# 34 expert rows per pass summed by VectorE, eight row groups behind each layer 1 chain, and an earlier first top-k

## The chip, the cores and the metric

The kernel runs on one core of one Trainium2 chip, in one launch. The metric is the device time in microseconds (us). Three runs of the kernel before gave 2399.25, 2401.9 and 2403.44 us. All arithmetic is float32, or float32r pairs in the first block.

## What is computed

The input is 256 tokens of width 1024. A first transformer block (one layer: mLSTM and attention mixer, then a gated feed-forward) is followed by a second block of two layers. Each of those layers has a mixer, a cross attention to 256 memory tokens, and an expert layer called PEER. The expert layer is what this case is about:

```
def block(start):                      # 128 tokens
    q = (xb @ wq).reshape(128, 8, 2, 128)
    s = einsum('thpd,hpnd->thpn', q, sub_keys)
    s1, i1 = top_k(s[:, :, 0], 16)
    s2, i2 = top_k(s[:, :, 1], 16)
    cand = s1[..., :, None] + s2[..., None, :]      # 256 per head
    top, pos = top_k(cand, 16)                      # 8 heads x 16 = 128 experts a token
    g = softmax(top)
    act = gelu(einsum('td,ted->te', xb, u[eid]))
    return einsum('te,ted->td', g * act, v[eid])
```

Each token picks 128 experts of 16384. For each it needs one row u (1024 numbers) for a dot product with its own activation, and one row v (1024 numbers) that is added with the weight g * gelu(dot).

## The kernel before, in words

Tokens lie on the 128 partitions, so 256 tokens are two token tiles, t = 0 and 1. Two layers times two tiles give four **passes** over expert rows, c = 0 to 3: (layer 0, t 0), (layer 0, t 1), (layer 1, t 0), (layer 1, t 1). A pass has SEL = 128 rows. "Row j" is the j-th expert of every token: one indirect DMA of GpSimd (line 749) gathers u and v, 8 KB per partition, 1 MiB in all, into one of RING = 8 slots (three in the arena, three in rows_b, two in rows_c). The rows are numbered n = 128 c + j over all passes.

A **group** is two rows (GROUP = 2), so a pass has 64 groups. The work of a group is:

- `dots(g)` on VectorE: one scalar_tensor_tensor of 128x1024 per row (line 2338), which multiplies u with H of the tile and accumulates, then three tiny instructions, the last of which signals dots_ready.
- `row_weights(g)` on ScalarE: a tanh, one Identity per row (line 1516) that gives the weight column p_w, and one Copy per row (line 1522) that makes a 128x128 diagonal matrix of that column.
- `weigh(g)` on TensorE: two float32 matmuls per row (line 883), diagonal times v, that accumulate 2 x 512 columns in two PSUM banks held for the pass. Each row increments rows_done. GpSimd issues row n only when rows_done says that row n - 8 was used, and only when the list of experts of its quarter of the pass is there (eid_ready).

After the last group, `add_rows(c)` on VectorE adds the two banks to X (line 2380).

The order is written out by hand. Pass 0 runs beside work of layer 0 (`joint`). Pass 1 runs beside the layer 1 **chain** of tile 0 (c = 2: `odd`, `cross`, `queries`), pass 2 beside the chain of tile 1 (c = 3), and pass 3 beside nothing. On each of the three engines the chain has calls `feed()`, each a place where the next group of the current pass is done; TensorE does weigh one place behind (its first group is done in `lead`). TensorE has 64 such calls in a chain, of which 63 find a group, so nothing is left for `drain()`, which does what remains of the pass. `dense` does one weight tile of 2 MB in four parts, with a feed after the second and the fourth part. The chain's weights come through the SP queue into six buffers of 512 KB.

The end of a chain, `queries`, makes the scores for the next pass in four quarters of two heads. On TensorE a quarter is a dense tile `p_q` and a small product `p_s`. ScalarE copies p_s into one buffer; from the second quarter on it first waits for lists_ready, that VectorE has read the quarter before. On VectorE `top_lists` finds the best 16 of each list (lines 2571 to 2587), `top_heads` the best 16 sums of two lists (it begins with the 128x512 sum to p_cand), `top_keys` the expert numbers (it ends with the write to p_eid), and `top_gates` the softmax. After a chain come, on VectorE, the rest of the pass, `lead` (the first group of the next pass), add_rows of the pass that ended, one feed, and norm1 of the next chain. LISTS_AT and HEADS_AT say beside which group of a pass the later quarters' steps run; `dots` calls them: heads at g = key - 1, keys at key + 1, gates at key + 3.

Eight masks-and-decays "levels" of the mixer (`odd`, lines 1158, 1171, 2441) stand beside VectorE's groups 14 to 21 of a pass.

Of the kernel before, what the change touches and what calls it, by code (L numbers as in the profile page):

```python
# [24 lines left out]
ALU = mybir.AluOpType  # L25
# [42 lines left out]
LISTS_AT = {2: (0, 1), 14: (0, 2), 22: (0, 3), 30: (1, 0), 38: (1, 1), 46: (1, 2), 54: (1, 3)}  # L68
HEADS_AT = [{g + 4: job for g, job in LISTS_AT.items()}, {}]
HEADS_AT += [{PK * (n - 1) + 3: (c, n) for n in range(1, PH // 2)} for c in (2, 3)]  # L70

# [248 lines left out]
def build(nc, io):  # L320
# [7 lines left out]
    with ExitStack() as ctx:  # L328
# [113 lines left out]
        p_qT, p_s = area(13840, 4, P), area(13328, 4, NK)  # L442
# [122 lines left out]
        def row_of(c, j):  # L565

            n = c * SEL + j
            return n, n % RING, n // RING

# [96 lines left out]
        def _(po):  # L666
# [88 lines left out]
        def _(pe):  # L755
# [120 lines left out]
            def weigh(g):  # L876

                c = at[0]
                for j in range(g * GROUP, (g + 1) * GROUP):
                    n, slot, turn = row_of(c, j)  # L880
                    pe.wait_ge(S_("diag_ready"), n + 1)
                    for b in range(2):
                        mm = pe.matmul(banks[:, plan.bank(f"p_v{c}", b), :], diag[:, n % DIAGS, :],  # L883
                                       rows[slot][:, D + b * BLK:D + (b + 1) * BLK], start=j == 0, stop=j == SEL - 1)
                    mm.then_inc(rows_done, 1)
# [25 lines left out]
            def dense(stage, i, blocks):  # L911
# [224 lines left out]
            def odd(c, t):  # L1136
# [116 lines left out]
                for i in range(2):  # L1253
                    dense(f"o_out.{c}", i, wide)

            def cross(c, t):
# [14 lines left out]
                feed()  # L1271
# [25 lines left out]
                for i in range(2):  # L1297
                    dense(f"x_o.{c}", i, wide)

            def queries(c, t):  # L1300

                turn_norm(c, 9, t)
                for n in range(PH // 2):
                    dense(f"p_q{n}.{c}", 0, blocks4)
# [139 lines left out]
        def _(act):  # L1444
# [64 lines left out]
            def row_weights(g):  # L1509
# [5 lines left out]
                for j in range(g * GROUP, (g + 1) * GROUP):  # L1515
                    step(act.activation(p_w[:, j:j + 1], p_tanh[:, j:j + 1], ACT.Identity, scale=p_half[:, j:j + 1],  # L1516
                                        bias=p_half[:, j:j + 1]))
                for j in range(g * GROUP, (g + 1) * GROUP):
                    n = row_of(c, j)[0]
                    if n >= DIAGS:  # L1520
                        act.wait_ge(rows_done, n - DIAGS + 1)
                    act.activation(diag[:, n % DIAGS, :], ident, ACT.Copy, scale=p_w[:, j:j + 1])\  # L1522
# [161 lines left out]
            def odd(c, t):  # L1684
# [7 lines left out]
                act.wait_ge(S_("lists_ready"), (PH // 2) * c)  # L1692
# [29 lines left out]

                decay(0)
# [48 lines left out]
                feed(4)  # L1772

            def cross(c, t):
# [12 lines left out]
                feed(2)  # L1787
# [5 lines left out]
                feed(4)  # L1793
# [79 lines left out]
            def queries(c, t):  # L1873
# [35 lines left out]
        def _(v):  # L1909
# [420 lines left out]
            def dots(g):  # L2330
# [15 lines left out]
                stt(p_poly[:, e], p_poly[:, e], 1.0, a, ALU.add, ALU.mult, "dots_ready")  # L2346
                work = p_work[CHAINS[min(c + 1, 3)][0]]
# [4 lines left out]
                if c == 0 and g in LISTS_AT:  # L2352
                    top_lists(*LISTS_AT[g])
# [20 lines left out]
            def add_rows(c):  # L2374

                t = CHAINS[c][1]
                v.wait_ge(rows_done, (c + 1) * SEL)
# [21 lines left out]
            def odd(c, t):  # L2399
# [4 lines left out]
                if c == 3:  # L2404
                    top_lists(2, 3)
# [109 lines left out]
                feed(6)  # L2515
                add_half(f"o_out.{c}", 0, t)
                feed(2)
                add_half(f"o_out.{c}", 1, t)

            def cross(c, t):  # L2520
# [5 lines left out]
                feed(3)  # L2526
                for g in range(2):
                    take_weighted(f"x_pv.{c}", g, H[:, t, g * BLK:(g + 1) * BLK], stat(272 + 2 * g, 2), XDH)
                feed(4)
                add_half(f"x_o.{c}", 0, t)  # L2530
                feed(2)
# [50 lines left out]
            def top_lists(c, n):  # L2582

                after(v, f"p_s{n}.{c}")
                b0, src, work = 4 * n, j_s[c][n] if c < 2 else p_s, p_work[c // 2]
# [49 lines left out]
            def queries(c, t):  # L2635
# [3 lines left out]
                for n in range(PH // 2 - 1):  # L2639
                    top_lists(c, n)  # L2640
                    feed()
                    if n == 0:
                        top_heads(c, 0, p_work[1])
                        top_keys(c, 0, p_work[1])
                    elif n == 1:
                        top_gates(c, 0)
                    feed()
# [15 lines left out]
            top_lists(3, 3)  # L2663
# [133 lines left out]
```

## Time and profile before

| | |
|---|---|
| median of three runs | 2401.9 us |
| the profiled execution, its own time | 2405.05 us |
| its span | 2403.2 us |
| granted TensorE clock, mean | 0.965 |
| TensorE, VectorE, ScalarE, GpSimd busy | 88%, 59%, 33%, 41% |
| bytes moved by the DMA engines | 777.37 MB |
| issues of expert rows | 512, of 1 MiB |
| issues of weights | 408, of 512 KB |

A busy share is an average over the whole span. The span has quite different parts: up to about 812 us no expert rows move; pass 0 ends at about 1171, pass 1 at about 1592, pass 2 at about 2040, and pass 3 runs to the end. These bounds are the issues of rows 128, 256 and 384. The profile's table of time windows shows for any stretch the busy time of each engine, the granted clock, the busy share of the 16 DMA engines and the GB/s; that is the view to read here.

### The profile page before, as it was taken

The page shows a single profiled execution, that of the slowest core. Times are in us where ns is not written, and L with a number is a line of the kernel's source. Part 1 is how long each engine was busy: PE and PEld are TensorE (multiplying, and loading weights), DVE is VectorE, ACT ScalarE, POOL GpSimd, SP SyncE. Part 2 cuts the span into 40 slices and gives each one's busy share as a digit, 9 for nine tenths or more (in the row PEclk, how much of TensorE's full clock was granted, in tenths as well). Part 3 has the DMA queues.
Part 4 walks back from the last instruction along what each step waited for, and adds up shares of the span by engine and source line. Part 5 has one row for each costly group of instructions (what it writes and reads, how often), then busy time and mean ns, then how long its engine had stood idle before and what let it go on. Part 6 is the DMA issues. An engine that isn't in the chain of part 4 may idle for free.

```text
span 2403.2 us, 25499 instructions
## 1 busy us (share of the span) xinstructions
PE 2110.4 (88%) x8646; PEld 1328.2 (55%) x8646; DVE 1410.0 (59%) x3661; ACT 795.7 (33%) x1837; POOL 988.1 (41%) x693
## 2 busy tenths in 40 slices
PE   6999979998989899998798999998989998787776
PEld 3855759987867655533245645464565555433322
DVE  5654141115341578888767664577587656867755
ACT  2322234344312233333333243323434332233332
POOL 2721547788721234344433233323323333344442
PEclk8999989999999999999999999999999999899999
DMA  8445444445442699999999999999989999799997
GB/s 326 177 169 190 167 149 160 166 173 193 172 149 79 251 423 422 423 407 402 420 421 419 385 419 420 421 387 367 421 356 400 412 421 414 293 403 414 422 425 300
DMA packets 139762, 777.37 MB, mean 323 GB/s; under 512 B 15512, under 2 KB 17688, under 8 KB 73072
## 3 DMA queue, kind: packets, MB, share of 16 engines
q0 software_dynamic: 75792, 547.25, 55.4%
q1 hardware_dynamic: 63696, 228.44, 25.8%
q8 instruction: 68, 1.11, 0.2%
q14 instruction: 62, 0.51, 0.1%
q10 hardware_dynamic: 144, 0.05, 0.0%
HBM read 774.62 MB, written 1.06 MB: 323 GB/s over the span
## 4 chain that ended last, share of the span: by engine, by line
PE 49%; DVE 23%; DMA 20%; ACT 4%; issue 2%; POOL 2%; SPq 0%; DVEq 0%; ACTq 0%; POOLq 0%
PE banks L795 16%; PE banks L883 15%; DMA rows_c<-in_uv,p_eid 8%; DMA rows_b<-in_uv,p_eid 6%; PE banks L920 6%; DMA W<-in_weights 3%; DVE rows_b L2338 3%; PE banks L1095 2%; DVE arena L2338 2%; DMA arena<-in_uv,p_eid 2%; PE banks L957 2%; DVE arena L1913 2%; DVE rows_c L2338 2%; ACT arena L1516 2%; PE banks L1322 1%
## 5 line engine op out<-in xcount | busy, mean ns | idle before, releaser
L699 POOL TENSOR_TENSOR W_lo<-W,W_hi 128x1024 fp32r<-128x1024 f32 x160 | 392.4, 2459 | 190.5 <-ACT W_hi L1463 189.6
L883 PE MATMUL banks<-arena 128*128 128x512 f32 x768 | 370.4, 621 | 90.3 <-ACT arena L1522 90.1
L749 POOL DMA_INDIRECT arena<-in_uv,p_eid x192 | 221.3, 1153 | 528.0 <-PE banks L883 422.7
L883 PE MATMUL banks<-rows_b,arena 128*128 128x512 f32 x768 | 358.3, 605 | 45.5 <-ACT arena L1522 45.5
L1514 ACT ACTIVATE arena<-arena 128x2 f32<-128x2 f32 x256 | 52.0, 203 | 827.5 <-DVE arena L1919 826.5
L749 POOL DMA_INDIRECT rows_b<-in_uv,p_eid x192 | 216.5, 1128 | 253.1 <-PE banks L883 237.9
L2338 DVE SCALAR_TENSOR_TENSOR rows_b<-rows_b,H 128x1024 f32<-128x1024 f32 x192 | 232.8, 1224 | 138.0 <-DMA rows_b<-in_uv,p_eid 136.7
L2338 DVE SCALAR_TENSOR_TENSOR arena<-arena,H 128x1024 f32<-128x1024 f32 x192 | 232.7, 1224 | 110.9 <-DMA arena<-in_uv,p_eid 108.1
L883 PEld LDWEIGHTS banks<-arena 128*128 128x128 f32 x768 | 144.1, 197 | 273.9 <-issue 153.1
L883 PE MATMUL banks<-rows_c,arena 128*128 128x512 f32 x512 | 245.7, 625 | 46.3 <-ACT arena L1522 46.2
L1463 ACT ACTIVATE W_hi<-W 128x1024 fp32r<-128x1024 f32 x160 | 168.3, 1058 | 321.3 <-PE banks L795 220.7
L883 PEld LDWEIGHTS banks<-rows_b,arena 128*128 128x128 f32 x768 | 144.7, 193 | 232.5 <-issue 162.8
L749 POOL DMA_INDIRECT rows_c<-in_uv,p_eid x128 | 148.4, 1159 | 274.8 <-PE banks L883 270.8
L2338 DVE SCALAR_TENSOR_TENSOR rows_c<-rows_c,H 128x1024 f32<-128x1024 f32 x128 | 154.6, 1225 | 84.7 <-DMA rows_c<-in_uv,p_eid 83.4
L1516 ACT ACTIVATE arena<-arena 128x1 f32<-128x1 f32 x512 | 197.9, 387 | 17.3
L795 PE MATMUL banks<-HT_hi,W_hi 128*128 128x256 f32 x640 | 185.4, 290 | 19.6 <-POOL W_lo L699 16.6
L883 PEld LDWEIGHTS banks<-rows_c,arena 128*128 128x128 f32 x512 | 98.4, 200 | 171.9 <-issue 103.9
L795 PE MATMUL banks<-HT_hi,W_lo 128*128 128x256 f32 x640 | 184.2, 288 | 0.0
L795 PE MATMUL banks<-HT_lo,W_hi 128*128 128x256 f32 x640 | 184.0, 287 | 0.0
L1522 ACT ACTIVATE arena<-const,arena 128x128 f32<-128x128 f32 x512 | 177.6, 394 | 8.2
L920 PEld LDWEIGHTS banks<-arena,W 128*128 128x128 f32 x1312 | 153.4, 193 | 23.1 <-issue 15.3
L920 PE MATMUL banks<-arena,W 128*128 128x128 f32 x1312 | 156.2, 276 | 8.1 <-DMA W<-in_weights 6.1
(297 smaller groups left out, 3021.1 us busy)
## 6 DMA issues: line engine op xcount, KB each, us to landing
W<-in_weights SPq DMA_DIRECT2D x408, 512.0 KB, 4.9
gain<-in_rows SPq DMA_DIRECT2D x7, 512.0 KB, 14.2
gain<-in_rows POOLq DMA_DIRECT2D x6, 512.0 KB, 5.0
arena<-in_keys SPq DMA_DIRECT2D x3, 1024.0 KB, 10.1
arena<-in_uv,p_eid POOLq DMA_INDIRECT x192, 11.8
rows_b<-in_uv,p_eid POOLq DMA_INDIRECT x192, 12.5
arena<-in_rows POOLq DMA_DIRECT2D x1, 2048.0 KB, 13.3
rows_c<-in_uv,p_eid POOLq DMA_INDIRECT x128, 11.8
```

What stands on the lines that cost most here:

```text
L699: po.tensor_tensor(W_lo[:, slot, :], W[:, (PARTS * n + part) % RAW_RING, :], W_hi[:, slot, :].bitcast(F32), ALU.subtract).then_inc(S_("lo_ ...
L749: po.indirect_dma_start(rows[slot], None, io[f"uv{l}"], bass.IndirectOffsetOnAxis(ap=p_eid[:, t, j:j + 1], axis=0))\
L795: mm = pe.matmul(bank[:, out], x if stationary else y, y if stationary else x, start=start, stop=last)
L883: mm = pe.matmul(banks[:, plan.bank(f"p_v{c}", b), :], diag[:, n % DIAGS, :], rows[slot][:, D + b * BLK:D + (b + 1) * BLK], start=j == 0, ...
L920: mm = pe.matmul(bank[:, out], x if stationary else y, y if stationary else x, start=part + b + j == 0, stop=part == PARTS - 1 and b == le ...
L957: mm = pe.matmul(bank, c_rep[:, k, :], w[:, j, :], start=(k == 0), stop=(k == KD - 1))
L1095: mm = pe.matmul(banks[:, plan.bank("down", 2 * c + t), :], x[:, k, t * P:(t + 1) * P], w[:, c * BLK:(c + 1) * BLK], start=(i + part + m = ...
L1463: act.activation(W_hi[:, q % SPLIT_RING, :], wait_landed(act, n, part), ACT.Copy).then_inc(S_("hi_made"), 1)
L1514: step(act.activation(p_tanh[:, e], p_poly[:, e], ACT.Tanh, scale=0.7978845608028654))
L1516: step(act.activation(p_w[:, j:j + 1], p_tanh[:, j:j + 1], ACT.Identity, scale=p_half[:, j:j + 1], bias=p_half[:, j:j + 1]))
L1522: act.activation(diag[:, n % DIAGS, :], ident, ACT.Copy, scale=p_w[:, j:j + 1])\
L2338: v.scalar_tensor_tensor(out=u, in0=u, scalar=1.0, in1=H[:, t, :], op0=ALU.mult, op1=ALU.mult, accum_out=p_act[:, j:j + 1]).then_inc(S_("r ...
```

## The change

1. **34 rows on VectorE.** In passes 1 and 2 the second row of each group 3 to 12 and 34 to 57 (34 rows a pass) is no longer weighed by TensorE: no diagonal, no matmuls. VectorE adds it to X, weight times v plus X, in one scalar_tensor_tensor of 128x1024, after the dots of the group that follows. It first waits for weight_ready from ScalarE. It signals row_added, on which GpSimd waits before it issues into that slot. X of the pass's tile isn't touched by the chain beside it, which works on the other tile.
2. **Places dropped.** Nine feeds per chain go on each engine: the second feed of the dense tiles o_out (2), x_o (2) and p_q (4), and one after x_s. One of TensorE's 64 calls found no group before, so eight groups (56 to 63) are now left for drain.
3. **First quarter first.** In `queries` VectorE does lists, heads and keys of quarter 0 back to back. The lists of quarters 1 to 3 move from the chain's end to the next pass (groups 1, 6, 9 of pass 2; 1, 14, 28 of pass 3), and the heads steps there move from keys 3, 19, 35 to 4, 26, 38 (pass 2) and 4, 18, 32 (pass 3). The scores have a buffer for each quarter, so ScalarE's waits on lists_ready between quarters go; one wait moves from before o_ik to before the first decay, since the new buffers share the place of the decays.

```diff
+LISTS_AT = [{2: (0, 1), ...}, {},
+            {1: (2, 1), 6: (2, 2), 9: (2, 3)}, {1: (3, 1), 14: (3, 2), 28: (3, 3)}]
+HEADS_AT = [{...}, {}, {4: (2, 1), 26: (2, 2), 38: (2, 3)}, {4: (3, 1), 18: (3, 2), 32: (3, 3)}]
+ADDED_IN = [(), (*range(3, 13), *range(34, 58)), (*range(3, 13), *range(34, 58)), ()]
-        p_qT, p_s = area(13840, 4, P), area(13328, 4, NK)
+        p_qT, p_s = area(13840, 4, P), [area(9744 + 512 * n, 4, NK) for n in range(PH // 2)]
+        def on_vector(n):
+            return n % GROUP == 1 and n % SEL // GROUP in ADDED_IN[n // SEL]
+        def added(n):
+            return sum(on_vector(m) for m in range(n))
...
-                    if n >= RING:
-                        po.wait_ge(rows_done, n - RING + 1)
+                    if n >= RING and on_vector(n - RING):
+                        po.wait_ge(S_("row_added"), added(n - RING + 1))
+                    elif n >= RING:
+                        po.wait_ge(rows_done, n - RING + 1 - added(n - RING + 1))
...
-            def dense(stage, i, blocks):
+            def dense(stage, i, blocks, hooks=(1, 3)):
...
-                    if part % 2:
+                    if part in hooks:
                         feed()
...
-                    feed()
-                    if n:
-                        act.wait_ge(S_("lists_ready"), (PH // 2) * c + n)
-                    take(p_s, f"p_s{n}.{c}")
+                    take(p_s[n], f"p_s{n}.{c}")
...
+                if g and on_vector(row_of(c, g * GROUP - 1)[0]):
+                    j = g * GROUP - 1
+                    n, slot, turn = row_of(c, j)
+                    v.wait_ge(S_("weight_ready"), added(n + 1))
+                    stt(X[:, t, :], rows[slot][:, D:2 * D], p_w[:, j:j + 1], X[:, t, :], ALU.mult, ALU.add, "row_added")
...
-                for n in range(PH // 2 - 1):
-                    top_lists(c, n)
-                    feed()
-                    if n == 0:
-                        top_heads(c, 0, p_work[1])
-                        top_keys(c, 0, p_work[1])
-                    elif n == 1:
-                        top_gates(c, 0)
-                    feed()
+                top_lists(c, 0)
+                top_heads(c, 0, p_work[1])
+                top_keys(c, 0, p_work[1])
+                feed()
+                top_gates(c, 0)
+                feed()
```

## Rows read from the trace of the kernel before

**Rows 1.** The page, 40 slices of 60 us and the two large DMA queues.

```profile
DMA  8445444445442699999999999999989999799997
GB/s 326 177 169 190 167 149 160 166 173 193 172 149 79 251 423 422 423 407 402 420 421 419 385 419 420 421 387 367 421 356 400 412 421 414 293 403 414 422 425 300
...
q0 software_dynamic: 75792, 547.25, 55.4%
q1 hardware_dynamic: 63696, 228.44, 25.8%
```

**Rows 2.** Time windows from row 128 on: length, engines' busy us, clock, DMA share, GB/s.

```profile
1171.00:1312.00 141.00, 125.27 (x431) 65.35 (x430) 93.62 (x221) 51.72 (x135) 51.73 (x46) 1.00 1.01 422
1312.00:1332.00 20.00, 18.50 (x96) 12.39 (x95) 18.75 (x37) 7.16 (x21) 6.30 (x6) 1.00 0.98 376
...
1348.00:1364.00 16.00, 16.00 (x85) 11.56 (x84) 14.76 (x52) 4.90 (x14) 3.74 (x4) 0.89 0.92 338
...
1600.00:1656.00 56.00, 46.52 (x207) 29.39 (x206) 47.33 (x178) 16.42 (x45) 16.84 (x14) 0.90 0.90 333
1656.00:1742.00 86.00, 85.57 (x309) 47.05 (x308) 52.33 (x128) 33.63 (x84) 30.50 (x27) 1.00 1.02 421
1742.00:1780.00 38.00, 31.88 (x157) 20.92 (x156) 35.59 (x88) 10.85 (x32) 9.34 (x9) 0.96 0.83 320
...
1840.00:1872.00 32.00, 30.00 (x119) 17.09 (x119) 23.87 (x68) 11.94 (x32) 12.22 (x11) 0.99 0.96 360
...
2040.00:2084.00 44.00, 35.53 (x154) 22.41 (x155) 36.70 (x161) 13.94 (x38) 12.70 (x12) 0.88 0.67 250
2084.00:2116.00 32.00, 24.27 (x49) 10.02 (x48) 26.91 (x74) 10.14 (x31) 13.99 (x12) 0.89 0.94 367
2116.00:2384.00 268.00, 202.94 (x432) 79.44 (x430) 171.69 (x438) 89.12 (x269) 125.64 (x105) 0.98 1.01 422
2384.00:2403.20 19.20, 7.40 (x16) 2.88 (x16) 7.42 (x22) 4.16 (x11) 0.00 (x0) 0.83 0.09 38
```

**Rows 3.** Timeline of GpSimd at both pass ends: last gather, first gather of the next pass.

```profile
1581.13 1.74 POOL L749 DMA_INDIRECT rows_c<-in_uv,p_eid  x1 [0.78 <-PE banks L883]
1592.17 1.80 POOL L749 DMA_INDIRECT arena<-in_uv,p_eid  x1 [9.30 <-DVE p_eid L1919]
...
2028.67 1.74 POOL L749 DMA_INDIRECT rows_c<-in_uv,p_eid  x1 [0.78 <-PE banks L883]
2039.70 1.80 POOL L749 DMA_INDIRECT arena<-in_uv,p_eid  x1 [9.29 <-DVE p_eid L1919]
```

**Rows 4.** Timeline of VectorE at the first pass end: quarter 0's heads, keys; quarter 1's lists.

```profile
1582.56 0.69 DVE L1913 TENSOR_TENSOR p_cand<-small 128x512 f32<-128x512 f32 x1
...
1591.71 0.19 DVE L1919 SCALAR_TENSOR_TENSOR p_eid<-p_i 128x32 uint32<-128x32 f32 x1
...
1597.22 0.87 DVE L2571 MAX8 small<-arena 128x8 f32<-128x128 f32 x4 [2.44 <-ACT arena L1556]
...
1602.10 0.20 DVE L2587 CAST small<-p_idx 128x64 f32<-128x64 uint32 x1
...
1612.18 0.87 DVE L2571 MAX8 small<-arena 128x8 f32<-128x128 f32 x4 [3.49 <-ACT arena L1556]
```

**Rows 5.** Timeline of VectorE: a heads step that begins inside the levels of pass 2.

```profile
1742.79 0.69 DVE L1913 TENSOR_TENSOR p_cand<-small 128x512 f32<-128x512 f32 x1
```

**Rows 6.** Timeline of TensorE: a group weighed without a wait, one after a wait.

```profile
1577.26 3.60 PE L883 MATMUL banks<-rows_c,arena 128*128 128x512 f32 x8
1580.70 3.73 PE L920 MATMUL banks<-arena,W 128*128 128x128 f32 x32
...
1755.03 5.40 PE L883 MATMUL banks<-rows_c,arena 128*128 128x512 f32 x8 [3.85 <-ACT arena L1522]
```

**Rows 7.** Groups of VectorE instructions by line, 1171 to 2384 us: busy, mean ns | idle before.

```profile
L2338 DVE SCALAR_TENSOR_TENSOR rows_b<-rows_b,H 128x1024 f32<-128x1024 f32 x147 | 178.2, 1224 | 105.9 <-DMA rows_b<-in_uv,p_eid 105.0
```

**Rows 8.** Line 749, gathers into rows_b over the span: minimum, median, maximum ns.

```profile
L749 POOL DMA_INDIRECT rows_b<-in_uv,p_eid x192: 932/937/1978, 818.4 to 2369.5; - x192
```

More of the change, by code:

```diff
@@ L65 @@
 CHAINS = [(l, t) for l in range(2) for t in range(2)]
-LISTS_AT = {2: (0, 1), 14: (0, 2), 22: (0, 3), 30: (1, 0), 38: (1, 1), 46: (1, 2), 54: (1, 3)}
-HEADS_AT = [{g + 4: job for g, job in LISTS_AT.items()}, {}]
-HEADS_AT += [{PK * (n - 1) + 3: (c, n) for n in range(1, PH // 2)} for c in (2, 3)]
+LISTS_AT = [{2: (0, 1), 14: (0, 2), 22: (0, 3), 30: (1, 0), 38: (1, 1), 46: (1, 2), 54: (1, 3)}, {},
+            {1: (2, 1), 6: (2, 2), 9: (2, 3)}, {1: (3, 1), 14: (3, 2), 28: (3, 3)}]
+HEADS_AT = [{g + 4: job for g, job in LISTS_AT[0].items()}, {}, {4: (2, 1), 26: (2, 2), 38: (2, 3)}, {4: (3, 1), 18: (3, 2), 32: (3, 3)}]
+ADDED_IN = [(), (*range(3, 13), *range(34, 58)), (*range(3, 13), *range(34, 58)), ()]
 COLS = {}
@@ L880, in weigh @@
                     n, slot, turn = row_of(c, j)
-                    pe.wait_ge(S_("diag_ready"), n + 1)
+                    if on_vector(n):
+                        continue
+                    m = n - added(n)
+                    pe.wait_ge(S_("diag_ready"), m + 1)
                     for b in range(2):
-                        mm = pe.matmul(banks[:, plan.bank(f"p_v{c}", b), :], diag[:, n % DIAGS, :],
+                        mm = pe.matmul(banks[:, plan.bank(f"p_v{c}", b), :], diag[:, m % DIAGS, :],
                                        rows[slot][:, D + b * BLK:D + (b + 1) * BLK], start=j == 0, stop=j == SEL - 1)
@@ L1253, in odd @@
                 for i in range(2):
-                    dense(f"o_out.{c}", i, wide)
+                    dense(f"o_out.{c}", i, wide, (1,))
             def cross(c, t):
@@ L1297, in cross @@
                 for i in range(2):
-                    dense(f"x_o.{c}", i, wide)
+                    dense(f"x_o.{c}", i, wide, (1,))
             def queries(c, t):
@@ L1303, in queries @@
                 for n in range(PH // 2):
-                    dense(f"p_q{n}.{c}", 0, blocks4)
+                    dense(f"p_q{n}.{c}", 0, blocks4, (1,))
                     if n == 0:
@@ L1516, in row_weights @@
                     step(act.activation(p_w[:, j:j + 1], p_tanh[:, j:j + 1], ACT.Identity, scale=p_half[:, j:j + 1],
-                                        bias=p_half[:, j:j + 1]))
+                                        bias=p_half[:, j:j + 1]), "weight_ready" if on_vector(row_of(c, j)[0]) else None)
                 for j in range(g * GROUP, (g + 1) * GROUP):
                     n = row_of(c, j)[0]
-                    if n >= DIAGS:
-                        act.wait_ge(rows_done, n - DIAGS + 1)
-                    act.activation(diag[:, n % DIAGS, :], ident, ACT.Copy, scale=p_w[:, j:j + 1])\
+                    if on_vector(n):
+                        continue
+                    m = n - added(n)
+                    if m >= DIAGS:
+                        act.wait_ge(rows_done, m - DIAGS + 1)
+                    act.activation(diag[:, m % DIAGS, :], ident, ACT.Copy, scale=p_w[:, j:j + 1])\
                         .then_inc(S_("diag_ready"), 1)
@@ L1771, in odd @@
                 feed()
-                feed(4)
+                feed(2)
             def cross(c, t):
@@ L2351, in dots @@
                     top_keys(*HEADS_AT[c][g - 1], work)
-                if c == 0 and g in LISTS_AT:
-                    top_lists(*LISTS_AT[g])
+                if g in LISTS_AT[c]:
+                    top_lists(*LISTS_AT[c][g])
                 if g + 1 in HEADS_AT[c]:
@@ L2376, in add_rows @@
                 t = CHAINS[c][1]
-                v.wait_ge(rows_done, (c + 1) * SEL)
+                v.wait_ge(rows_done, (c + 1) * SEL - added((c + 1) * SEL))
                 for b in range(2):
@@ L2584, in top_lists @@
                 after(v, f"p_s{n}.{c}")
-                b0, src, work = 4 * n, j_s[c][n] if c < 2 else p_s, p_work[c // 2]
+                b0, src, work = 4 * n, j_s[c][n] if c < 2 else p_s[n], p_work[c // 2]
                 top16([(p_v16[:, b0 + j, :], p_idx[:, j, :], src[:, j, :], work[:, j * NK:(j + 1) * NK]) for j in range(4)])
```

20 lines of the change are left out of this document (8 added, 12 removed).

## The prediction

> **What bounds the kernel now.** I read the page's slices first. From slice 14 on (840 us) the DMA line stands at 9 nearly everywhere, and the GB/s line at 419 to 425 with a few holes [rows 1]. The reader should see a ceiling: no slice goes over 425, whatever the engines do. Two thirds of the packets' time is that of the expert rows, the rest that of the weights. Then I cut the time after row 128 into windows, to put a number on each hole [rows 2]. In the clean windows (1171 to 1312, 1656 to 1742, 2116 to 2384) the DMA engines move 421 to 422 GB/s at a share of 1.01, while TensorE is busy 89%, 99.5% and 76% of them, and VectorE 66%, 61% and 64%. TensorE's load differs by a quarter and the traffic does not: the DMA engines are the bound, and in 1656 to 1742 TensorE is level with them. So the question is not how much engine work goes, but how many bytes' worth of time the DMA engines were left without work. Bytes are the same after the change.
>
> A window's loss is its length times (1 - its GB/s / 422) [rows 2]:
> - 1312 to 1332 and 1348 to 1364, pass 1, levels and the index top-k after them: 20 x 0.109 = 2.2 and 16 x 0.199 = 3.2 us
> - 1600 to 1656, end of pass 1: 56 x 0.211 = 11.8 us
> - 1742 to 1780, pass 2, levels: 38 x 0.242 = 9.2 us
> - 1840 to 1872, pass 2: 32 x 0.147 = 4.7 us
> - 2040 to 2084 and 2084 to 2116, end of pass 2: 44 x 0.408 = 17.9 and 32 x 0.130 = 4.2 us
>
> They sum to 53.2 us. The last 19.2 us, at 38 GB/s, are what follows the last rows; the change does not touch them. A change that moves no bytes can't go below 2403.2 - 53.2 = 2350 us of span by this account, give or take the 1% by which 425 differs from 422.
>
> **Part 1, rows to VectorE.** Removed on TensorE: a group of two rows takes 3.44 us from its start to the next product's [rows 6], so a row is 1.72 us, 34 are 58 us a pass, 117 us in both. On ScalarE 34 diagonals a pass, off the path. Added on VectorE: an instruction with two inputs of 128x1024, like the dot product, which takes 1.224 us [rows 7]; 34 are 42 us a pass, 83 us in both. Where does it lie? Groups of a pass beside a chain have at least 2 x 1.049 MB / 422 GB/s = 4.97 us of DMA time each, and with the chain's 18 tiles of 2.1 MB (89 us over 64 groups) about 6.4 us. VectorE needs 2 x 1.22 + some 0.6 = 3.1 us a group, with the added row 4.3 us. It fits, with 2 us left on average for the chain's own steps. In 1171 to 1312, where ten adds fall, 93.6 busy us of 141 become about 106. So I take 0 for both signs: 117 us of TensorE are hidden behind the DMA engines, and 83 us of VectorE too. The bounds are wide: at best TensorE's relief fills holes I count elsewhere; at worst each add lies on the path (83 us).
>
> The new wait stands on VectorE, for the weight of the group before. Behind it are the add, the slot's release, and every later dot and chain step. ScalarE makes a group's weights within about 1 us of dots_ready unless it sits in a take of the chain, and VectorE first does the next group's dots (2.5 us or more), so the wait is usually over when it is reached. I checked the order of feeds: in `cross` VectorE's group 44 asks for ScalarE's 43, which stands behind the take of the first x_q tile, where TensorE weighs 40 and 41. VectorE could not run further ahead anyway, since group 44 lies in the slot of 40. GpSimd now waits for VectorE in every second issue: an odd slot is free only after the next group has landed, was dotted and the add is done, some 9 us after landing. That holds one or two of the eight slots longer.
>
> **Part 2, places dropped.** No instruction goes. Nine calls fewer, one of them spare, so eight groups (16 rows, 40 us of DMA time) stand behind the chain. They are cover: while VectorE does the first top-k, rows of this pass are still to be fetched.
>
> **Part 3, order.** Before, quarter 0's heads and keys take 1582.56 to 1591.90, 9.3 us [rows 4]; the pass's last row was issued at 1581.13 and the next pass's first at 1592.17, after 9.3 us of waiting for p_eid. At the end of pass 2 it is the same, 2028.67 to 2039.70 [rows 3]. The ring of eight slots runs empty there, and the two quarters' lists that follow (5.1 us each, each after a wait of 2.4 and 3.5 us for ScalarE's copy [rows 4]) keep VectorE from the rows while it refills. This is the hole of 1600 to 1656, and of 2040 to 2116. After: when p_s of quarter 0 is there, VectorE stands at group 54, rows up to about group 58 are issued and five groups are not. Lists, heads and keys last 5.1 + 9.3 = 14.4 us; the rows in flight and three p_q tiles (6.3 MB, 15 us) cover them. The next list of experts is there before GpSimd asks. When the pass ends, the ring is full of the next pass's rows.
>
> What is late next is VectorE at the pass's start: quarter 1's lists (5.1 us) stand ahead of norm1 of the next chain, heads and keys (9.3 us) beside groups 3 to 5, two more lists at 6 and 9, and in pass 2 ten adds (12 us). By my count VectorE needs about 100 us from the last landing of pass 1 to group 13, and the DMA engines have 28 rows and five tiles, 70 + 25 = 95 us, and may run eight rows (20 us) ahead. Close, but covered by the ring, which now starts full. In the middle of passes the heads steps move: the one that begins in the levels at 1742.79 [rows 5] holds up the chain, and TensorE waits 3.85 us [rows 6]. It goes to groups 25 and 27, in the index top-k, which loses 3.2 us in pass 1 without any heads step.
>
> **Sum.** Ends of passes: 11.8 + 17.9 + 4.2 = 33.9 us lost, of which I leave 5 for VectorE's late start (bounds 0 and all of it): 29 gained. Levels of pass 2: 9.2 becomes the 2.2 that pass 1 loses, and 3 are lost anew at groups 25 to 27: 4 gained. The holes of pass 1 and of 1840 to 1872 stay. Together 33 us. The profiled execution is 2405.05 us with 1.85 us around its span; it becomes 2372. It lies 3.15 us over the median of the three runs, so the median goes from 2401.9 to 2369 us.
>
> On TensorE's clock: after a wait of 3.85 us a group takes 5.40 us where it takes 3.60 otherwise [rows 6], and the window's granted clock is 0.96; the stretch was partly at 1.2 instead of 2.4 GHz. By the Trainium skill (TensorE: Matmul & The Clock Gate, Part 1) the slow state is the default and activity releases it, so work taken off TensorE can be given back as a slower clock. At 1.8 us for each of 68 groups that would be 122 us, all that was saved; it would be hidden like the saving, and changes no term above.
>
> **Rivals.**
> - *VectorE is the bound at each pass's start.* For it: lists, heads, keys and adds crowd there, and in 1600 to 1656 VectorE is busy 85%. Against it: the ring starts full. Half of the 33.9 us comes back: gain 16, 2386 us.
> - *TensorE was the bound beside the chains.* For it: 99.5% busy in 1656 to 1742. Against it: 422 GB/s at 89% busy. Its 117 us would then fill all holes down to the floor: 2349 us.
> - *It does not do what it says:* the eight groups behind the chain cover the first top-k, but the chain ends later by as much, or the hole only moves. Within 5 us of 2402.
> - *Slower: slots are released too late.* If the odd slot's longer hold, with the wait for ScalarE, brings the rows in flight below what keeps 422 GB/s, each add is on the path: 68 x 1.22 = 83 us, less the 33: 2452 us. It decides from the point where VectorE's time for a group, with its waits, exceeds the group's DMA time of 5 to 6.4 us, against 4.3 us without waits.
> - *Slower: GpSimd issues too slowly.* Gathers take 0.937 us in the median and up to 1.978 us [rows 8]. If each add makes one gather 1.04 us longer and that shows, 68 x 1.04 = 71, less 33: 2440 us. Against it: GpSimd is idle half of 2116 to 2384, its densest window [rows 2]. The Trainium skill (GPSIMD Engine Reference, section 1, Specifications) says that GpSimd shares its SBUF interfaces with VectorE, with contention when a VectorE instruction has two SBUF inputs, as the add has; the spread of the gathers fits that.
>
> **Chances.** Forecast 0.61, VectorE at the start 0.15, TensorE 0.08, no effect 0.07, late slots 0.06, GpSimd 0.03. The range of 8 in 10 reaches from just over the floor to between the second case and no effect: 2352 to 2395 us. About 0.2% (5 us) is what a measurement can tell from no change. Faster 0.84, same 0.07, slower 0.09.
>
> **What the profile after should show.** No wait of GpSimd for p_eid except at the very start of pass 0; GB/s of 415 or more through both pass ends; TensorE busy less by about 115 us over the span, with a lower granted clock; VectorE busy more by about 83 us; VectorE's wait at the add small in total (under 20 us). The forecast is wrong if the clean windows rise above 425 GB/s, if holes open in groups 3 to 12 or 34 to 57 with GpSimd waiting for VectorE, or if the start of pass 2 runs below 400 GB/s for more than 40 us.

## The result, and the profile after

The changed kernel takes 2392.13 us (2390.23 to 2396.19, 7 runs), the kernel before 2402.08 us beside it. The ratio is 0.9954, 95% interval [0.9943, 0.9966]: 11 us faster, where 33 were forecast. The direction was right. The size was three times too large, and the gain does not come from the part that the forecast gave it to. The profiled execution's span is 2390.3 us, 12.9 us less than before.

The page after (busy time of the engines, the GB/s line in slices of 60 us), GpSimd's waits for VectorE from the waits view (total us, times, longest), and the adds by line (busy, mean ns | idle before).

```profile
PE 2035.8 (85%) x8374; PEld 1293.0 (54%) x8374; DVE 1499.1 (63%) x3729; ACT 776.3 (32%) x1769; POOL 993.5 (42%) x693
...
GB/s 330 175 162 198 167 151 160 167 169 196 168 159 80 232 423 421 424 402 400 415 421 422 384 397 420 421 415 397 421 416 321 402 421 369 410 411 422 415 425 302
```

```profile
POOL arena L762 <- DVE p_eid L1934: 81.2, 1, 81.2
POOL rows_b L762 <- DVE X L1934: 77.1, 21, 7.3
```

```profile
L1934 DVE SCALAR_TENSOR_TENSOR X<-rows_b,arena,X 128x1024 f32<-128x1024 f32 x32 | 41.1, 1284 | 9.9 <-ACT arena L1531 8.8
```

VectorE is busy 89 us more (1410.0 before) and TensorE 75 us less (2110.4 before). GpSimd waits for a list of experts once, at the very start of pass 0; both waits of 9.3 us at the pass ends [rows 3] are gone. It does wait for adds now, 105.1 us in 33 waits over all slots (the two groups not shown are 17.9 and 10.1 us). The ceiling is where it was: the best slices read 424 and 425, as in [rows 1]. The mean granted clock is 0.945, 0.965 before: 117 us of matmuls left TensorE by the prediction's count, and its busy time fell by only 75.

Time windows of the changed kernel, columns as in [rows 2]:

```profile
1171.00:1312.00 141.00, 115.24 (x390) 59.90 (x389) 106.03 (x231) 49.00 (x125) 53.43 (x46) 0.96 1.01 422
1312.00:1332.00 20.00, 18.50 (x95) 12.38 (x94) 18.75 (x37) 7.17 (x21) 6.35 (x6) 1.00 0.99 386
1348.00:1364.00 16.00, 16.00 (x87) 11.96 (x86) 14.73 (x53) 4.94 (x15) 3.74 (x4) 0.92 0.94 341
1396.00:1430.00 34.00, 32.82 (x111) 17.24 (x111) 22.92 (x51) 13.16 (x35) 16.17 (x14) 0.96 0.98 376
...
1600.00:1632.00 32.00, 22.31 (x52) 9.24 (x52) 23.88 (x84) 9.50 (x27) 14.21 (x12) 0.98 1.01 426
1632.00:1648.00 16.00, 13.58 (x51) 7.99 (x50) 15.45 (x44) 6.19 (x18) 4.61 (x4) 0.72 0.83 330
...
1756.00:1780.00 24.00, 24.00 (x151) 18.27 (x150) 13.96 (x30) 7.45 (x18) 4.64 (x5) 1.00 1.02 407
...
1808.00:1832.00 24.00, 20.01 (x65) 12.09 (x64) 19.33 (x47) 10.91 (x33) 5.48 (x6) 0.93 0.66 246
1832.00:1872.00 40.00, 36.93 (x136) 20.27 (x135) 29.71 (x73) 16.14 (x43) 17.42 (x16) 0.96 0.95 351
...
2012.00:2036.00 24.00, 21.24 (x103) 13.22 (x101) 14.93 (x32) 7.78 (x21) 11.40 (x9) 1.00 0.76 287
2036.00:2084.00 48.00, 30.80 (x64) 12.23 (x64) 37.84 (x128) 14.52 (x43) 19.43 (x18) 0.96 1.01 426
2084.00:2104.00 20.00, 18.37 (x36) 7.80 (x37) 17.08 (x43) 8.36 (x26) 9.21 (x8) 0.83 0.91 351
```

The losses, by the same rule as in the prediction (length times 1 - GB/s / 422), in us:

| where | before | forecast | after |
|---|---|---|---|
| pass 1, levels and index top-k | 5.4 | 5.4 | 1.7 + 3.1 = 4.8 |
| pass 1, 1396 to 1430 | - | - | 3.7 |
| both pass ends and starts | 33.9 | 5 | 3.5 + 7.7 + 3.4 = 14.6 |
| pass 2, levels | 9.2 | 2.2 | 0.9 |
| pass 2, groups 25 to 35 | 4.7 | 7.7 | 10.0 + 6.7 = 16.7 |
| sum | 53.2 | 20.3 | 40.7 |

The account closes: 53.2 - 40.7 = 12.5 us, and the span is 12.9 us shorter. So the question is why two of its rows came out 10 and 9 us worse than forecast (a third, of 3.7 us, was not forecast at all). The larger question, which the result alone doesn't raise, is which of the three parts made the gain.

### The profile page after: what moved, and what is told of

It is laid out like the page before. It is cut to its first block, busy times and chain, and to the rows that moved or that the text cites. A ratio compares the mean times of both kernels' runs of the same rounds, so it can differ in the third digit from the quotient of the medians.

```text
span 2390.3 us, 25020 instructions
## 1 busy us (share of the span) xinstructions
PE 2035.8 (85%) x8374; PEld 1293.0 (54%) x8374; DVE 1499.1 (63%) x3729; ACT 776.3 (32%) x1769; POOL 993.5 (42%) x693
## 4 chain that ended last, share of the span: by engine, by line
PE 47%; DVE 23%; DMA 22%; ACT 4%; issue 2%; POOL 2%; SPq 0%; DVEq 0%; ACTq 0%; POOLq 0%
PE banks L808 17%; PE banks L899 13%; DMA rows_c<-in_uv,p_eid 10%; DMA rows_b<-in_uv,p_eid 6%; PE banks L936 6%; DMA W<-in_weights 5%; DVE rows_b L2353 3%; PE banks L1111 2%; DVE rows_c L2353 2%; DVE arena L2353 2%; PE banks L973 2%; DVE arena L1928 2%; PE banks L1337 1%; DVE arena L1934 1%; ACT arena L1531 1%
## 5 line engine op out<-in xcount | busy, mean ns | idle before, releaser
L899 PE MATMUL banks<-arena 128*128 128x512 f32 x696 | 346.1, 635 | 96.0 <-ACT arena L1540 95.7
L899 PE MATMUL banks<-rows_b,arena 128*128 128x512 f32 x640 | 318.6, 638 | 61.8 <-ACT arena L1540 61.8
L899 PEld LDWEIGHTS banks<-arena 128*128 128x128 f32 x696 | 132.0, 200 | 268.7 <-issue 138.8
L899 PE MATMUL banks<-rows_c,arena 128*128 128x512 f32 x440 | 218.1, 638 | 52.5 <-ACT arena L1540 52.4
L899 PEld LDWEIGHTS banks<-rows_b,arena 128*128 128x128 f32 x640 | 126.1, 203 | 231.8 <-issue 143.0
L936 PEld LDWEIGHTS banks<-arena,W 128*128 128x128 f32 x1312 | 158.7, 198 | 31.9 <-issue 17.1
L936 PE MATMUL banks<-arena,W 128*128 128x128 f32 x1312 | 162.1, 282 | 14.0 <-DMA W<-in_weights 14.0
L899 PEld LDWEIGHTS banks<-rows_c,arena 128*128 128x128 f32 x440 | 84.8, 201 | 158.7 <-issue 85.8
L1540 ACT ACTIVATE arena<-const,arena 128x128 f32<-128x128 f32 x444 | 157.8, 395 | 8.3
```

The source lines that it names most:

```text
L1540: act.activation(diag[:, m % DIAGS, :], ident, ACT.Copy, scale=p_w[:, j:j + 1])\
```

## The experiments

All were measured beside the kernel before, whose medians were 2403.8, 2403.6 and 2404.0 us in the three sets. The changed kernel has its ratio from the result above, so kernels are compared by their ratios, and "us" below is (ratio - 1) x 2403 where no other source is given. A ratio's interval is some 3 to 5 us either way.

### TensorE relieved in the kernel before

```diff
-                    for b in range(2):
+                    for b in range(1 if c in (1, 2) and (3 <= g < 13 or 34 <= g < 58) else 2):
```

> The kernel before, with TensorE's second matmul of both rows left out in groups 3 to 12 and 34 to 57 of passes 1 and 2 (so the second half of X lacks those rows). That takes 34 x 1.72 = 58 us of TensorE work from each pass and gives nothing to VectorE. Theory D (the DMA engines bound everything from 840 us on, engine work shows only where it opens a hole in the traffic): within 6 us of the kernel before, 2396 to 2402 us. Theory P (TensorE bounds the stretches beside the chains): 20 to 50 us faster, down to the floor of 2350.

Measured: 2399.82 us, ratio 0.9981 [0.9970, 0.9993]. Matmuls worth 117 us by the prediction's count bring 4.6 us. In the kernel before TensorE is not the bound. TensorE's busy time falls by 77 us (from 2110.4 to 2033.0) at a mean granted clock of 0.945 in place of 0.965, so some 40 of the 117 us went into a slower clock.

### The adds alone in the kernel before

Part 1 of the change, nothing of parts 2 and 3.

> The kernel before, with the first part of the change alone: 34 rows of passes 1 and 2 added to X by VectorE, all places and the top-k order as before. Theory D: within 6 us of the kernel before. Theory P: 20 us faster or more. Theory V (VectorE's 83 us of adds and its waits lie on the path at least in part): 2410 us or more.

Measured: 2401.73 us, ratio 0.9993 [0.9978, 1.0008]. No change that can be told from noise: here 68 adds on VectorE cost nothing, and what they take off TensorE gives nothing.

### The changed kernel without its adds

```diff
-ADDED_IN = [(), (*range(3, 13), *range(34, 58)), (*range(3, 13), *range(34, 58)), ()]
+ADDED_IN = [(), (), (), ()]
```

> The changed kernel without its first part: no row is added by VectorE; dropped places and new top-k order stay. Theory D: the gain is that of the order, 2386 to 2394 us. If the adds carry the gain (theory P), it is near 2402 us. If the adds cost (theory V), it is faster than the changed kernel by 8 us or more, about 2384 us or less.

Measured: 2427.36 us, ratio 1.0095 [1.0078, 1.0111]: **slower than before by 23 us**, which no theory had. Parts 2 and 3 alone are a loss, and the adds, worth nothing in the kernel before, are worth 34 us behind them. Two windows show the place of most of it: they lose 14.9 and 21.4 us, 36.3 together, where the changed kernel lost 14.6 at its pass ends and starts. That is at least 22 of the 34 us; what is left lies elsewhere and was not followed. Time windows, then TensorE's timeline (start, duration, instruction, [idle before <- releaser]) through one p_q tile of pass 1, and the same tile's start and the next one's in the kernel before:

```profile
1544.00:1604.00 60.00, 57.21 (x339) 42.81 (x339) 32.58 (x110) 16.70 (x45) 12.11 (x12) 0.96 0.88 317
...
2004.00:2068.00 64.00, 61.21 (x348) 44.56 (x347) 35.38 (x119) 19.00 (x51) 13.90 (x14) 0.96 0.78 281
```

```profile
1574.04 3.74 PE L936 MATMUL banks<-arena,W 128*128 128x128 f32 x32
1577.61 3.60 PE L899 MATMUL banks<-rows_b,arena 128*128 128x512 f32 x8
1581.05 3.73 PE L936 MATMUL banks<-arena,W 128*128 128x128 f32 x32
1585.47 1.16 PE L1325 MATMUL banks<-arena 128*128 128x128 f32 x8 [0.69 <-ACT arena L1574]
1586.46 3.74 PE L936 MATMUL banks<-arena,W 128*128 128x128 f32 x32
```

```profile
1573.69 3.74 PE L920 MATMUL banks<-arena,W 128*128 128x128 f32 x32
...
1588.60 3.74 PE L920 MATMUL banks<-arena,W 128*128 128x128 f32 x32
```

TensorE has one gap of 0.69 us, for ScalarE's copy ahead of the scores: half a tile, a group, half a tile, the scores, 1586.46 - 1574.04 = 12.42 us. With its one place a tile takes two rows and 2.1 MB of weights, 4.2 MB, in that time: 338 GB/s. With two places, as in the kernel before, a tile takes 1588.60 - 1573.69 = 14.91 us for 6.3 MB, 422 GB/s, which is just the ceiling. So dropping a place in p_q makes TensorE the bound over four tiles, and GpSimd gets its slots back too slowly: in 1544 to 1604 its waits, up to 9.8 us each, are for rows that TensorE has not weighed yet. VectorE is at 54%: it waits for rows that weren't asked for.

### Heads step of quarter 2 back at key 19

```diff
-{4: (2, 1), 26: (2, 2), 38: (2, 3)}
+{4: (2, 1), 19: (2, 2), 38: (2, 3)}
```

> The changed kernel with one number undone: the heads step of quarter 2 in pass 2 is back at key 19 (heads at group 18, keys at 20, in the levels) instead of 26. Theory H (the new hole at 1808 to 1832 us, 10.0 us, comes from heads and keys at groups 25 and 27, in VectorE's index top-k): that hole shrinks to about 3 us and a hole of about 9 us comes back in the levels, so the time stays within 5 us of the changed kernel. Rival (the hole comes from VectorE starting the pass late, with lists and adds): the hole near group 28 stays, a second one in the levels is added, and the time is 8 us or more above the changed kernel.

Measured: 2385.18 us, ratio 0.9924 [0.9905, 0.9943], 7 us faster than the changed kernel (the two intervals just touch). The time lies below what theory H allowed (within 5 us of the changed kernel), the holes moved as it said. Its time windows:

```profile
1748.00:1772.00 24.00, 23.92 (x117) 15.80 (x116) 22.06 (x51) 6.48 (x20) 6.37 (x6) 0.91 0.78 276
1808.00:1832.00 24.00, 21.38 (x73) 11.91 (x72) 19.80 (x45) 14.87 (x45) 8.12 (x7) 1.00 1.02 422
2004.00:2024.00 20.00, 18.14 (x82) 11.04 (x83) 12.74 (x26) 6.61 (x19) 8.35 (x8) 1.00 0.72 262
```

The hole at 1808 is gone (422 for 246 GB/s), the one in the levels is back (24 x 0.346 = 8.3 us). The hole ahead of the end of pass 2 is as large as in the changed kernel (2004 to 2024, 7.6 us). So the changed kernel's move saved 8 us in the levels and cost more behind them. Where its price comes from, its own timelines of VectorE and TensorE show, and below them the same two groups of TensorE with key 19:

```profile
1787.88 0.69 DVE L1928 TENSOR_TENSOR p_cand<-small 128x512 f32<-128x512 f32 x1
...
1792.71 0.43 DVE L2495 MAX8 st<-arena 128x8 f32<-128x256 f32 x1
```

```profile
1801.84 6.77 PE L899 MATMUL banks<-rows_b,arena 128*128 128x512 f32 x8 [3.18 <-ACT arena L1540]
...
1821.65 5.40 PE L899 MATMUL banks<-arena 128*128 128x512 f32 x8 [3.99 <-ACT arena L1540]
```

```profile
1809.75 3.70 PE L899 MATMUL banks<-rows_c,arena 128*128 128x512 f32 x8 [0.40 <-ACT arena L1540]
1815.92 3.70 PE L899 MATMUL banks<-arena 128*128 128x512 f32 x8 [0.31 <-ACT arena L1540]
```

The heads (4.8 us) stand between two rounds of the index top-k, so the chain's result and the next dots come later, and TensorE waits twice: 3.18 and 3.99 us. With key 19 the waits there are 0.40 and 0.31 us. Each long wait is followed by a slower group, 6.77 and 5.40 us where 3.60 is normal; the granted clock was 0.58 in 1800 to 1808 and 0.86 in 1816 to 1824. That is 7.2 us of waiting and 3.2 + 1.8 = 5.0 us of slow matmuls, 12.2 us in all. Against key 19 it is 6.5 us more of waiting and 4.8 of slow matmuls, 11.3 us, and the windows there lost 16.7 - 4.7 = 12.0 us more than before.

### The other combinations of the three parts

To tell the three parts apart takes all eight combinations. The four that were left follow. In the two with the new order and all places the gates of quarter 0 come three groups after its keys, not one; in the two with the old order and dropped places VectorE drops eight places a chain, not nine.

**Part 3 alone** (new order, all nine places, no adds).

> The kernel before with part 3 alone (first quarter's top-k ahead, lists and heads moved); all 34 rows a pass are weighed by TensorE and all nine places are kept. Two theories of why places dropped and new order together were 24 us slower without the adds. Theory Q (the dropped places): each p_q tile of the chain's end releases one group of rows in about 12.4 us where 5 us of DMA time are wanted, so the loss is of the places; the order alone then brings the pass ends back, at least 10 us: 2380 to 2393 us, no hole of more than 5 us at groups 50 to 63. Theory O (the new order costs it, VectorE kept from the rows by 14 us of lists, heads and keys in one piece): 2415 to 2430 us.

Measured: 2410.45 us, ratio 1.0017 [1.0004, 1.0030].

**Part 2 alone** (nine places fewer, old order, no adds).

> The kernel before with part 2 alone: nine places fewer a chain, the old order of the top-k, no adds. Theory Q: TensorE releases rows too slowly through the chain's last tiles, holes of some 15 to 20 us at each pass end as in the kernel with parts 2 and 3, while the eight groups left behind the chain cover part of the first top-k: 2410 to 2430 us. Theory O: the places cost nothing and the cover helps: 2395 to 2404 us.

Measured: 2423.18 us, ratio 1.0068 [1.0050, 1.0086]. In 1540 to 1596 it moves 320 GB/s, in 1996 to 2056 275, which is 13.5 and 20.9 us lost.

**Parts 1 and 3** (the changed kernel with all nine places).

> The changed kernel with all nine places kept: parts 1 and 3 without part 2. If part 2 is only a cost (theory Q), this is faster than the changed kernel, since nothing starves at the p_q tiles: 2375 to 2388 us, no hole of 7 us at the end of pass 2. If part 2 is what brings the gain at the pass ends (the cover my prediction named), the next pass starts with an empty ring and this is 2395 to 2405 us.

Measured: 2408.0 us, ratio 1.0015 [1.0003, 1.0026].

**Parts 1 and 2** (the old order).

> Parts 1 and 2 without part 3: adds and dropped places on the old order of the top-k. It closes the set of eight combinations. Theory Q+ (the dropped places leave groups that cover the first top-k, and cost TensorE's pace at the chain's end; the adds give that pace back): the 18 us or more by which the places alone were slower go, and the pass ends keep the cover: 2385 to 2397 us; what part 3 adds is then small, since in its place the hole of 9 us in the levels stays where the changed kernel has 16 us at groups 31 to 35. Rival (the new order is the part that brings the pass ends back, the places only make room for it): 2400 to 2415 us.

Measured: 2394.94 us, ratio 0.9957 [0.9944, 0.9971].

All eight, in us against the kernel before:

| | old order | new order |
|---|---|---|
| all places, no adds | 0 | +4 |
| all places, adds | -2 | +4 |
| places dropped, no adds | +16 | +23 |
| places dropped, adds | -10 | -11 |

Theory Q is right on the places alone (+16), and wrong that they are only a cost: with adds they bring 8 us on the old order and 15 on the new. On the order alone both missed: it brings nothing back, as O had it, but costs 4 us and not 12 or more, and the 10 us and more that Q expected of it at the pass ends don't come. Parts 1 and 3 came out 3 us above the second case of the expectation (2395 to 2405, the cover of part 2 is what brings the gain) and 20 us above the first. Parts 1 and 2 came out as theory Q+ had it (2385 to 2397). The new order by itself only replaces one wait by a longer one. GpSimd, TensorE and VectorE at the end of pass 2, parts 1 and 3 alone:

```profile
2044.14 0.94 POOL L762 DMA_INDIRECT arena<-in_uv,p_eid  x1 [16.02 <-PE banks L899]
```

```profile
2026.76 3.73 PE L936 MATMUL banks<-arena,W 128*128 128x128 f32 x32
2039.59 5.83 PE L899 MATMUL banks<-arena 128*128 128x512 f32 x8 [9.10 <-ACT arena L1541]
```

```profile
2020.64 0.87 DVE L2591 MAX8 small<-arena 128x8 f32<-128x128 f32 x4 [5.12 <-ACT arena L1575]
...
2034.90 0.19 DVE L1936 SCALAR_TENSOR_TENSOR p_eid<-p_i 128x32 uint32<-128x32 f32 x1
```

VectorE is in lists, heads and keys from 2020.64 to 2035.09. With all places used, no group is left behind the chain for TensorE to live on; it waits 9.10 us for the diagonals of a group whose dots stand behind the top-k, and GpSimd 16.02 us for a slot, where it waited 9.29 for the list [rows 3]. Windows of this kernel and of parts 1 and 2:

```profile
1592.00:1612.00 20.00, 20.00 (x95) 13.01 (x95) 9.67 (x29) 6.70 (x19) 4.52 (x5) 0.88 0.74 260
...
2040.00:2108.00 68.00, 57.99 (x235) 34.27 (x235) 47.66 (x154) 21.28 (x60) 20.43 (x20) 0.92 0.80 299
```

```profile
1636.00:1652.00 16.00, 12.09 (x46) 7.28 (x47) 15.41 (x46) 6.13 (x18) 4.11 (x4) 0.79 0.64 241
...
1756.00:1780.00 24.00, 23.92 (x117) 15.81 (x116) 21.82 (x51) 6.67 (x20) 6.39 (x6) 0.91 0.80 273
1808.00:1832.00 24.00, 23.29 (x91) 14.61 (x91) 20.14 (x52) 12.01 (x37) 7.35 (x7) 1.00 1.02 419
...
2012.00:2044.00 32.00, 26.17 (x109) 15.35 (x108) 28.27 (x95) 10.56 (x30) 12.48 (x10) 0.89 0.81 297
2044.00:2084.00 40.00, 27.37 (x58) 10.77 (x57) 31.59 (x109) 11.86 (x35) 16.95 (x15) 0.96 1.01 421
2084.00:2104.00 20.00, 14.84 (x31) 6.09 (x30) 18.56 (x48) 7.26 (x22) 9.78 (x8) 0.91 0.92 342
```

Parts 1 and 2 run at 421 GB/s from 2044 on with the top-k in its old order, and GpSimd no longer waits for a list at the pass ends. Ends and starts of passes lose 6.9 + 9.5 + 3.8 = 20.2 us, where the kernel before lost 33.9 and the changed one 14.6: dropped places and adds do at the pass end most of what I had credited to the order.

### TensorE relieved instead of adds

The changed kernel without adds, with one of TensorE's two matmuls a row left out in the groups where adds stood (half of X lacks these rows; ScalarE still makes all diagonals).

```diff
-ADDED_IN = [(), (*range(3, 13), *range(34, 58)), (*range(3, 13), *range(34, 58)), ()]
+ADDED_IN = [(), (), (), ()]
...
-                    for b in range(2):
+                    for b in range(1 if c in (1, 2) and (3 <= g < 13 or 34 <= g < 58) else 2):
```

> The changed kernel without adds (2427 us), with one of TensorE's two matmuls of each row left out in groups 3 to 12 and 34 to 57 of passes 1 and 2: the second 512 columns of v for these rows are not summed. TensorE has as much less to do as with the adds (1.72 us a group), VectorE nothing more. Theory T (the adds are worth 35 us there because TensorE's time per group sets when rows are released): 2383 to 2396 us, the holes at groups 43 and 55 to 63 gone. Rival R (what helps is the release of every second slot by VectorE, not TensorE's time): it stays at 2415 us or more.

Measured: 2391.19 us, ratio 0.9948 [0.9930, 0.9965]. Theory T holds: with the same relief of TensorE and nothing on VectorE it is as fast as the changed kernel (0.9954), 1.4 us apart with intervals that overlap. The window of the last tiles of pass 1 and the timeline of one tile, to be held against 317 GB/s and 12.42 us:

```profile
1544.00:1604.00 60.00, 49.59 (x251) 32.64 (x250) 36.87 (x114) 17.17 (x48) 19.47 (x18) 0.97 1.01 415
```

```profile
1563.54 3.74 PE L936 MATMUL banks<-arena,W 128*128 128x128 f32 x32
1567.11 1.88 PE L899 MATMUL banks<-rows_c,arena 128*128 128x512 f32 x4
1568.83 3.73 PE L936 MATMUL banks<-arena,W 128*128 128x128 f32 x32
1573.25 1.16 PE L1325 MATMUL banks<-arena 128*128 128x128 f32 x8 [0.69 <-ACT arena L1574]
1574.24 1.88 PE L899 MATMUL banks<-arena 128*128 128x512 f32 x4
```

A tile takes 1574.24 - 1563.54 = 10.70 us, 4.2 MB in it are 392 GB/s. The changed kernel's own takes 10.71 (1545.64 to 1556.35).

### The second place of the last p_q tiles given back

Tiles 2 and 3 of the second chain alone; ScalarE gets the same place.

```diff
-                    dense(f"p_q{n}.{c}", 0, blocks4, (1,))
+                    dense(f"p_q{n}.{c}", 0, blocks4, (1, 3) if c == 3 and n >= 2 else (1,))
```

> The changed kernel with the second place of the p_q tiles 2 and 3 given back in the second chain alone, on TensorE and ScalarE. Theory Q (at the end of pass 2 rows go out at the pace at which TensorE releases them, one group in about 10.7 us a tile, and there are no weights of a next chain to fill the gap): the 7.7 us hole of 2012 to 2036 goes to 3 or less and the time falls by 3 to 6 us, 2386 to 2389 us. Rival (VectorE's top-k of the first quarter keeps the rows from being used, whatever places TensorE has): the hole stays over 6 us and the time is within 2 us of 2392.

Measured: 2388.88 us, ratio 0.9929 [0.9909, 0.9948]. The difference to the changed kernel, 6 us, is within what the two intervals allow for as chance, but the window shows most of the hole gone: 24 x (1 - 388/422) = 1.9 us for 7.7. Time and hole are as theory Q had them (2386 to 2389, 3 us or less).

```profile
2008.00:2032.00 24.00, 23.00 (x124) 15.96 (x124) 19.44 (x42) 10.50 (x29) 11.63 (x11) 1.00 0.99 388
```

### Both mends together

The last edit, with the heads step at key 11 and at key 19.

> The changed kernel with the second place of p_q tiles 2 and 3 given back in the second chain and the heads step of quarter 2 in pass 2 moved from groups 25 to 27 to groups 10 to 12, ahead of the levels and of the index top-k. Theory H (that step holds VectorE wherever it collides with the chain's own VectorE work): both the 16 us at 1808 to 1872 and the 8 us in the levels go, the two edits add up: 2372 to 2380 us. Rival (VectorE is full at the pass's start, with two lists and ten adds): a hole of 8 us or more opens in groups 8 to 16 and the time is 2381 us or more.

Measured: 2376.43 us, ratio 0.9889 [0.9872, 0.9906].

> The same with that heads step at groups 18 to 20, the place of the kernel before. If the two edits add up (7 us and 3 us measured one by one): 2380 to 2384 us, with the 8 us hole in the levels. If theory H is right it is 4 us or more above the kernel with the step at groups 10 to 12; if the pass's start is full it is the faster of the two.

Measured: 2379.61 us, ratio 0.9906 [0.9890, 0.9921]. Time windows with key 11, then with key 19:

```profile
1740.00:1768.00 28.00, 26.20 (x139) 17.97 (x138) 24.63 (x51) 8.67 (x25) 8.51 (x8) 1.00 0.99 373
...
1800.00:1832.00 32.00, 29.37 (x99) 16.70 (x98) 25.86 (x63) 17.27 (x51) 11.17 (x10) 1.00 1.01 414
...
2020.00:2064.00 44.00, 33.31 (x68) 13.02 (x66) 34.02 (x116) 14.40 (x42) 18.90 (x17) 0.92 1.01 423
```

```profile
1744.00:1768.00 24.00, 23.24 (x116) 15.30 (x116) 21.26 (x50) 7.27 (x21) 7.29 (x7) 0.94 0.74 276
```

The first came as theory H had it (2372 to 2380). The second, for which theory H wanted 4 us or more above the first, is 3 us above it by the medians and 4 by the ratios. With key 11 the levels lose 28 x 0.116 = 3.3 us instead of 8.3, and 1800 to 1832 hardly anything. The intervals of the two overlap and their ratios lie 4 us apart: the windows show the hole in the levels, but that key 11 is the faster kernel is not shown. They are 27 and 23 us faster than the kernel before; key 11 has the lowest median of the study, 16 us below the changed kernel, and the interval of either ends below that of the changed one.

## Why the prediction was right, and where it failed

**The ceiling and the account of holes: right.** Relief of TensorE alone, 117 us by count, gave 5 us, the best slices stayed at 425 GB/s, and the sum of the window losses explains 12.5 of the 12.9 us.

**Adds hidden on VectorE: right.** The kernel with TensorE relieved instead has nothing more on VectorE and is 0.0006 of the time apart, less than either interval. An add takes 1.284 us in the mean, not 1.224; VectorE waits 8.8 us in all for weights (under 20 forecast).

**Adds worth nothing: the step that failed in its reason.** "So I take 0 for both signs" was priced in the kernel before, and there it holds (-2 us). In the changed kernel they are worth 34 us. I priced each part against the kernel before and summed; the terms don't add. Another part of the same diff made TensorE the bound over stretches, and there the saving showed.

**Part 2, "No instruction goes": failed.** I looked only at what it leaves behind the chain (the eight groups of cover, which is right: with adds and without dropped places the kernel is 4 us slower than before). I didn't ask what a chain tile does with one place fewer: 338 GB/s. With the rows I had [rows 6], 3.44 us a group and 3.73 us for half a tile, the sum could have been made: 3.44 + 2 x 3.73 = 10.9 us even without the scores, for 4.2 MB, at most 385 GB/s. The adds bring a tile to 392 GB/s, still under 422. At the end of pass 1 that does not show (414 GB/s in 1544 to 1604); at the end of pass 2 it does, 7.7 us. The likely reason, not tried by itself, is that the next chain's weights are fetched meanwhile at the first, and that the last weight load of the program is issued at 2004.04, ahead of the second. The other 6.9 of the 14.6 us lie at the pass starts.

**Part 3 brings the pass ends back, 29 us: failed as to the part, and as to size.** Both waits for p_eid are gone as written, and from 2036 the traffic stands at 426 GB/s. The 415 GB/s or more through both pass ends did not come (287 in 2012 to 2036, 330 and 351 at the starts). And it is not the order that does it: from the old order to the new, with adds and dropped places, there is 1 us, and the waits for p_eid are gone in the old order too. That 1 us holds two moves: the heads step at key 26 costs 7 us (against key 19), and the rest of the new order is worth about 8 us (ratio 0.9924 with key 19, 0.9957 in the old order), not 29.

**"What is late next is VectorE at the pass's start": mostly right.** It costs 3.5 and 3.4 us, at 1632 and 2084, with VectorE busy 15.45 of 16 and 17.08 of 20 us: 6.9 us against 5 for all of it.

**Levels and groups 25 to 27: the mechanism right, the size off.** Forecast 7 us gained and 3 lost; measured 8.3 and 12.0. I priced the collision with the index top-k by what pass 1 loses there without a heads step, and it isn't a sum of the two. I also wrote that TensorE's slower clock "changes no term above". The slower groups after the two waits of 1801.84 and 1821.65 are 5.0 of the 12.2 us, and in 1832 to 1872 TensorE is busy 36.93 of 40 us. Over the span the clock took back some 40 of the 117 us, and "TensorE busy less by about 115 us" came out as 75: the prediction named the lower clock but left it out of that count.

**Rivals.** Slots released too late: no. In 1171 to 1312 GpSimd waits 14.9 us for adds at 422 GB/s, in the holes of 1808 to 1872, 2012 to 2036, 1632 to 1648 and 2084 to 2104 never, and in 1396 to 1430 once, 1.3 us. GpSimd too slow: no; it is busy 993.5 us, 42% of the span. The changed kernel without adds has 973.8 us, so the adds may have lengthened GpSimd's work by 20 us, none of which shows in the time; in the kernel before they did so by 3 us (988.1 to 991.3). The Trainium skill (GPSIMD Engine Reference, section 1, Specifications) has it contend with VectorE instructions of two SBUF inputs; the trace agrees in the direction, and 20 us is the most by which a kernel with adds exceeds its like without them. The 0.15 for VectorE at the start came nearer in size (2386) than the forecast, but by luck, as only 6.9 us of its cause were there. The range (2352 to 2395) holds the result because it was drawn wide enough to reach that rival.

The small loss of 1396 to 1430 (3.7 us, TensorE busy 32.82 of 34; the kernel before moved 418 GB/s there) was not tried by itself and stays open. GpSimd's waits in it are nearly all for TensorE.

## What to carry to other kernels

Price the parts of a change in the kernel that the others leave behind, not each in the kernel before: here work taken off a hidden engine was worth 2 us alone and 34 us once another part had made that engine the bound. When rows or tiles share a hand-written order, work out for each stretch bytes over the slowest engine's time for one period (4.2 MB in 12.42 us), and compare with the ceiling; a busy share of the whole pass does not show it. A moved step is best put where neither the chain nor the pass is tight, and each target needs its own price: the same 9 us of heads and keys cost about 8 us in the levels and 12 in and behind the index top-k; ahead of both, the windows of the levels and of the index top-k lose about 4 us in all.

## What the runs showed that was not expected

- A TensorE group after a wait of 3.18 us took 6.77 us, one after 3.99 us 5.40, against 3.60: the longer wait did not bring the longer group. At the lower of the two clock levels (1.2 GHz) all through, 3.44 us would be 6.9, so the first ran nearly all at that level (granted clock 0.58 in 1800 to 1808) and the second in part.
- An add into X takes 1.284 us, a dot of the same operation and size 1.224. Why was not followed.
- Two windows, of 32 and 48 us, moved 426 GB/s. The Trainium skill (HBM Reference, Specifications) has a core that streams alone at about 425, bounded by its 16 DMA engines; the trace agrees.
